# Grouped attention by pairs of heads on array halves, its result with features on partitions, and six V tiles in the odd layer

**Profile.** The page is one execution under the profiler, slowest core; times in us unless marked ns, Lnnn a source line. Parts: engine busy times, 40 slices in busy tenths (PEclk is TensorE's granted clock), DMA queues, the critical chain, the costliest instruction groups (busy, mean ns, idle before and its releaser), DMA issues.

```text
span 2577.7 us, 31491 instructions
## 1 busy us (share of the span) xinstructions
PE 2116.2 (82%) x13112; PEld 1061.2 (41%) x13112; DVE 702.1 (27%) x1245; ACT 442.5 (17%) x993; POOL 162.1 (6%) x147
## 2 busy tenths in 40 slices
PE   5997999963776967999999986999999477777774
PEld 0643666643776432333333323554674122222221
DVE  0106332259767251111111112000581500000001
ACT  1113221166520010000000002000460000000001
POOL 0000000021111000111111000000000000000000
PEclk9998999985757988999999998999999699999997
DMA  8225432014112336999999973210212499999996
GB/s 339 88 98 185 148 115 81 9 35 131 65 35 99 139 140 238 369 394 388 390 399 383 395 302 107 62 48 0 103 38 99 163 415 414 414 414 414 414 414 237
DMA packets 113315, 562.21 MB, mean 218 GB/s; under 512 B 13424, under 2 KB 26224, under 8 KB 64032
## 3 DMA queue, kind: packets, MB, share of 16 engines
q1 hardware_dynamic: 102080, 522.55, 51.9%
q0 software_dynamic: 9776, 32.48, 4.6%
q10 hardware_dynamic: 1328, 5.24, 0.5%
HBM read 530.77 MB, written 29.46 MB: 217 GB/s over the span
## 4 chain that ended last, share of the span: by engine, by line
PE 63%; DMA 22%; DVE 9%; ACT 3%; issue 2%; SPq 1%; POOL 0%; DVEq 0%; ACTq 0%; POOLq 0%
PE ps L1805 15%; DMA work_sb<-expert_w_up 7%; PE ps L1569 5%; PE ps L1813 5%; DMA work_sb<-expert_w_gate 5%; DMA work_sb<-expert_w_down 5%; PE ps L458 4%; PE ps L2069 4%; PE ps L754 3%; PE ps L643 2%; PE ps L2047 2%; PE ps L2056 2%; PE ps L241 2%; DMA ring_sb<-expert_w_up 2%; DMA ring_sb<-ada_w 2%
## 5 line engine op out<-in xcount | busy, mean ns | idle before, releaser
L1805 PE MATMUL ps<-work_sb 128*32 128x512 f32 (+1 forms) x2304 | 364.9, 600 | 74.9 <-DMA work_sb<-expert_w_gate 33.4
L1805 PE MATMUL ps<-ring_sb,work_sb 128*32 128x512 f32 (+1 forms) x2304 | 362.1, 601 | 65.4 <-DMA ring_sb<-expert_w_up 28.6
L1805 PEld LDWEIGHTS ps<-work_sb 128*32 128x32 f32 (+1 forms) x2304 | 114.5, 120 | 307.6 <-issue 307.2
L1805 PEld LDWEIGHTS ps<-ring_sb,work_sb 128*32 128x32 f32 (+1 forms) x2304 | 108.2, 120 | 290.9 <-issue 273.1
L1913 DVE TENSOR_TENSOR work_sb<-ps,work_sb 128x512 f32<-128x512 f32 x32 | 20.6, 686 | 658.0 <-PE ps L1813 330.0
L1569 PE MATMUL ps<-ring_sb,work_sb 128*128 128x512 f32 x320 | 137.9, 593 | 2.5 <-DVE work_sb L2185 1.7
L1884 ACT ACTIVATE work_sb<-ps 128x1024 f32<-128x1024 f32 x16 | 16.4, 1023 | 607.3 <-PE ps L1805 307.8
L241 PE MATMUL ps<-ring_sb,sT_sb 128*32 128x512 f32 x384 | 97.0, 649 | 26.5 <-DMA ring_sb<-ada_w 26.4
L458 PE MATMUL ps<-ring_sb,work_sb 128*128 128x512 f32 (+1 forms) x288 | 105.9, 530 | 0.9 <-DVE work_sb L353 0.9
L1964 POOL DMA_INDIRECT hl_rows<-work_sb x32 | 45.6, 1425 | 965.3 <-DVE work_sb L1927 869.1
L1813 PE MATMUL ps<-work_sb 128*32 128x512 f32 x768 | 100.6, 592 | 0.0
(11 more groups left out here) (360 smaller groups left out, 2642.7 us busy)
## 6 DMA issues: line engine op xcount, KB each, us to landing
work_sb<-expert_w_gate SPq DMA_DIRECT2D x64, 1024.0 KB, 11.3
ring_sb<-expert_w_gate SPq DMA_DIRECT2D x64, 1024.0 KB, 9.8
ring_sb<-expert_w_up SPq DMA_DIRECT2D x64, 1024.0 KB, 15.7
work_sb<-expert_w_up SPq DMA_DIRECT2D x64, 1024.0 KB, 14.7
ring_sb<-expert_w_down SPq DMA_DIRECT2D x64, 1024.0 KB, 13.6
work_sb<-expert_w_down SPq DMA_DIRECT2D x64, 1024.0 KB, 13.6
ring_sb<-ada_w SPq DMA_DIRECT2D x96, 512.0 KB, 4.8
ring_sb<-wout SPq DMA_DIRECT2D x16, 512.0 KB, 6.4
```

The source lines that it names most:

```text
L1805: mm = pe.matmul(ps[g:g + wide, bank + n, :], lat_src[:, k, g:g + wide], us[e][:, n * 512:(n + 1) * 512], start=(k == 0), stop=(k == KT - 1))
```

**Timings so far.**

| What | us |
|---|---|
| median of 3 runs | 2576.67 |
| profiled execution, its time / its span | 2579.55 / 2577.7 |
| stretch 268 to 414 (768-key items): TensorE busy of 146.00 | 145.66 |
| the same stretch: VectorE / ScalarE busy | 55.66 / 40.36 |
| an item of 256 keys, start to start (245.11 to 247.39) | 2.28 |
| one maximum over 768 keys / one exponential over them | 0.957 / 0.900 |
| one accumulator read after an exponential | 0.193 |
| one copy of 128x512 out of PSUM, VectorE / ScalarE | 0.680 / 0.587 |
| start of the output transposes / of the output projection | 837.8 / 846.6 |
| stretch 1725 to 1822 (V projection): TensorE busy of 97.00 | 96.94 |

**Computes.**

```python
def attend_gqa(q, keys, vals):          # 8 query heads, 2 key/value heads, 64 wide
    s = jnp.einsum('bqhgd,bkhd->bhgqk', q, keys).astype(F32)
    p = jax.nn.softmax(s, axis=-1).astype(vals.dtype)
    return jnp.einsum('bhgqk,bkhd->bqhgd', p, vals)
...
    # even layer: latent queries see context and latent keys (768), context queries the 256 context keys
    y_lat = jnp.concatenate([gated_out(o_lat_a, pl[1], out_norm_g), o_lat_b], axis=-1) @ w_out
...
    # odd layer: q, k and v of all tokens, then a window of 8 grid rows and 16 columns beside the context keys
    p = (a @ w_in).reshape(bn, n, 3, C_HEADS, HEAD_DIM)
```

**Modification.** Grouped attention goes by pairs of heads, one of each kv head, 24 pairs in all. Queries of the two heads lie on the two partition halves (QT), without zeros, and each head's scores contract over 64 rows in one half of the array. A pair's scores fill three PSUM banks, which are held once. The second 256 scores of head 0 go to a bank that head 1 also writes, behind a semaphore (`gq_half`); head 0's exponential is split in two, whose sums are added later. In the values matmul V is stationary (64 columns for each head, in its half of the array) and P moves, so that the result has features on partitions. Reciprocal sums are spread over partitions by matmuls against the identity (`spread`), copied to SBUF and multiplied in. The result lies as the output projection wants it: six DMAs move it to YT during DeltaNet, four of the eight column blocks are transposed instead of eight, and the rows of w_out are permuted to match. In the odd layer the two 64-row edges of V share one tile, as two matmuls on column halves, so six tiles are projected instead of seven; the zero halves are set by memset.

```diff
-        wout0=a["even_w_out"][0],
+        wout0=c(a["even_w_out"][0][np.concatenate([np.arange(512), 512 + perm])]),
...
-        QTP = region(16200, 8 * TOK, "p (s t) -> p s t", s=8)
+        QT = region(16200, 4 * TOK, "p (c t) -> p c t", c=4)
...
-                nc.vector.tensor_copy(QTP[0:64, 0::2, tt * P:(tt + 1) * P],
-                                      ps[0:64, 2 * (tt % 2), :].rearrange("p (s n) -> p s n", s=4)).then_inc(bqt_dve, 1)
+                nc.vector.tensor_copy(QT[:, :, tt * P:(tt + 1) * P],
+                                      ps[:, 2 * (tt % 2), :].rearrange("p (c n) -> p c n", c=4)).then_inc(bqt_dve, 1)
...
+        def exps(n, j=None):
+            return 2 * n + max(n - 4 * CT, 0) + (j or 0)
+        SCORES = ps[:, 0:3, :].rearrange("p b n -> p (b n)")
         def gqa_pe(pe):
             pe.wait_ge(bqt_dve, NT)
             pe.wait_ge(bqt_act, NT)
             def scores(n):
-                if n >= 2:
-                    pe.wait_ge(gq_exp, n - 1)
-                b, q = 2 * (n % 2), QTP[:, n % 8, n // 8 * P:(n // 8 + 1) * P]
-                mm = pe.matmul(ps[:, b, 0:min(512, keys(n))], q, KTB[:, 0:min(512, keys(n))], start=True, stop=True)
-                if keys(n) > 512:
-                    mm = pe.matmul(ps[:, b + 1, 0:keys(n) - 512], q, KTB[:, 512:keys(n)], start=True, stop=True)
+                if n >= 1:
+                    pe.wait_ge(gq_exp, exps(n))
+                tt, c = n // 4, n % 4
+                if short(n):
+                    parts = [(0, 0, 0, CTX), (1, 2, 0, CTX)]
+                else:
+                    parts = [(0, 0, 0, 512), (1, 1, 0, 256), (1, 2, 256, 512), (0, 1, 512, 256)]
+                for e, bank, first, width in parts:
+                    col = 256 if (e, bank) == (1, 1) else 0
+                    if (e, bank) == (0, 1):
+                        pe.wait_ge(gq_half, n - 4 * CT + 1)
+                    mm = pe.matmul(ps[:, bank, col:col + width], QT[half(e), c, tt * P:(tt + 1) * P],
+                                   KTB[half(e), first:first + width], start=True, stop=True)
+                    if (e, bank) == (1, 1):
+                        mm.then_inc(gq_half, 1)
                 mm.then_inc(gq_s, 1)
+            def turn(n):
+                for e in range(2):
+                    pe.wait_ge(gq_exp, exps(n, e + 1))
+                    if n >= 1:
+                        pe.wait_ge((gq_ptd, gq_pta)[e], n)
+                    for i in range(2 if short(n) else 4):
+                        tr = pe.transpose(ps[:, 3 + e, i * P:(i + 1) * P], PB[:, n % 2, e, i * P:(i + 1) * P], IDENT)
+                    tr.then_inc(gq_tr, 1)
+                if short(n):
+                    return
+                pe.wait_ge(gq_exp, exps(n, 3))
+                if n % 4 == 0:
+                    pe.wait_ge(hd_rb, n // 4)
+                for e in range(2):
+                    for i in range(2):
+                        tr = pe.transpose(ps[:, 5, (2 * e + i) * P:(2 * e + i + 1) * P],
+                                          PB[:, n % 2, e, (4 + i) * P:(5 + i) * P], IDENT)
+                tr.then_inc(gq_tr, 1)
             def values(n):
-                nk, kv = keys(n) // P, n % 2
+                tt, c, nk = n // 4, n % 4, CT if short(n) else NT
+                pe.wait_ge(gq_ptd, n + 1)
                 pe.wait_ge(gq_pta, n + 1)
-                pe.wait_ge(gq_ptd, n + 1)
+                if c == 0 and tt >= 1:
+                    pe.wait_ge(gq_o, tt)
+                for i in range(nk):
+                    for e in range(2):
+                        mm = pe.matmul(ps[half(e), 6, c * P:(c + 1) * P], VB[:, i, e * HD:(e + 1) * HD],
+                                       PT[:, n % 2, e, i * P:(i + 1) * P], start=(i == 0), stop=(i == nk - 1))
+                mm.then_inc(gq_pv, 1)
+            def spread(tt):
+                pe.wait_ge(gq_rinv, tt + 1)
+                pe.wait_ge(gq_ptd, 4 * tt + 4)
+                for c in range(4):
+                    for e in range(2):
+                        i = 8 * tt + 2 * c + e
+                        mm = pe.matmul(ps[half(e), 5, c * P:(c + 1) * P], bc(RINV[:, i:i + 1], [P, HD]), IDENT,
+                                       start=True, stop=True)
+                mm.then_inc(hd_r, 1)
+            scores(0)
+            for n in range(PAIRS):
+                if n + 1 < PAIRS:
+                    scores(n + 1)
+                turn(n)
+                if n >= 1:
+                    values(n - 1)
                 if n % 8 == 0 and n >= 8:
-                    pe.wait_ge(gq_o, n // 8)
-                for c in range(nk):
-                    mm = pe.matmul(ps[:, 6, n % 8 * HD:(n % 8 + 1) * HD], PT[:, n % 2, c * P:(c + 1) * P],
-                                   VB[:, c, kv * HD:(kv + 1) * HD], start=(c == 0), stop=(c == nk - 1))
-                mm.then_inc(gq_pv, 1)
-            scores(0)
-            for n in range(ITEMS):
-                if n + 1 < ITEMS:
-                    scores(n + 1)
-                pe.wait_ge(gq_exp, n + 1)
-                if n >= 1:
-                    pe.wait_ge(gq_pta, n)
-                    pe.wait_ge(gq_ptd, n)
-                nk = keys(n) // P
-                for c in range(nk):
-                    bank, col = (4 + c // 4, c % 4 * P) if nk > 2 else (4 + c, 0)
-                    tr = pe.transpose(ps[:, bank, col:col + P], PB[:, n % 2, c * P:(c + 1) * P], IDENT)
-                tr.then_inc(gq_tr, 1)
-                if n % 16 == 0 and n >= 16:
-                    pe.wait_ge(rows_ok, 3 + n // 16)
+                    pe.wait_ge(rows_ok, 3 + n // 8)
                 if n == 0:
                     pe.wait_ge(g_act, 1)
                     pe.wait_ge(g_rowT, 1)
-                ada_matmuls(pe, 1, n, 7)
-                if n >= 1:
-                    values(n - 1)
-            values(ITEMS - 1)
+                landed(pe, ada_at(1, 2 * n))
+                landed(pe, ada_at(1, 2 * n + 1))
+                ada_matmuls(pe, 1, 2 * n, 7)
+                ada_matmuls(pe, 1, 2 * n + 1, 7)
+                if n % 4 == 3:
+                    spread(n // 4)
+            values(PAIRS - 1)
         def gqa_dve(dve, step):
-            def copy_p(n):
-                dve.wait_ge(gq_tr, n + 1)
+            def maxima(n):
+                dve.wait_ge(gq_s, n + 1)
+                if n >= 2:
+                    dve.wait_ge(gq_exp, exps(n - 1))
+                for e in range(2):
+                    i = 2 * (n % 2) + e
+                    src = ps[:, 2 * e, 0:CTX] if short(n) else SCORES[:, TOK * e:TOK * e + TOK]
+                    nc.vector.tensor_reduce(NEGM[:, i:i + 1], src, AX, ALU.max, negate=True).then_inc(gq_max, 1)
+            def turned(n):
+                dve.wait_ge(gq_tr, exps(n, 1))
                 if n >= 2:
                     dve.wait_ge(gq_pv, n - 1)
-                m = 512 if keys(n) > CTX else P
-                nc.vector.tensor_copy(PT[:, n % 2, 0:m], ps[:, 4, 0:m]).then_inc(gq_ptd, 1)
-            def tile_out(tt):
-                dve.wait_ge(gq_exp, 8 * tt + 8)
-                nc.vector.reciprocal(RINV[:, 8 * tt:8 * tt + 8], RSUM[:, 8 * tt:8 * tt + 8]).then_inc(gq_rinv, 1)
-                dve.wait_ge(gq_rinv, tt + 1)
-                dve.wait_ge(gq_pv, 8 * tt + 8)
-                nc.vector.tensor_tensor(
-                    YC[:, tt, 512:1024].rearrange("p (e s d) -> p s e d", e=2, d=HD),
-                    ps[:, 6, :].rearrange("p (s e d) -> p s e d", e=2, d=HD),
-                    bc(RINV[:, 8 * tt:8 * tt + 8].rearrange("p (s e) -> p s e", e=2).unsqueeze(3), [P, 4, 2, HD]),
-                    ALU.mult).then_inc(gq_o, 1)
-            for n in range(ITEMS + 1):
-                if n < ITEMS:
-                    dve.wait_ge(gq_s, n + 1)
-                    if n >= 2:
-                        dve.wait_ge(gq_exp, n - 1)
-                    nc.vector.tensor_reduce(NEGM[:, n % 2:n % 2 + 1],
-                                            ps[:, 2 * (n % 2):2 * (n % 2) + 2, :].rearrange("p b n -> p (b n)")[:, 0:keys(n)],
-                                            AX, ALU.max, negate=True).then_inc(gq_max, 1)
-                if n >= 1:
-                    copy_p(n - 1)
-                if n >= 9 and n % 8 == 1:
-                    tile_out(n // 8 - 1)
-                if n >= 1 and n % 16 == 0:
-                    ada_rows_dve(dve, 1, n // 16 - 1, 7)
-            tile_out(NT - 1)
+                if short(n):
+                    nc.vector.tensor_copy(PT[:, n % 2, 0, 0:CTX], ps[:, 3, 0:CTX]).then_inc(gq_ptd, 1)
+                else:
+                    nc.vector.tensor_copy(PT[:, n % 2, 0, 0:512], ps[:, 3, :])
+                    dve.wait_ge(gq_tr, exps(n, 3))
+                    nc.vector.tensor_copy(PT[:, n % 2, :, 512:TOK], ps[:, 5, :].rearrange("p (e n) -> p e n", e=2))                         .then_inc(gq_ptd, 1)
+            def inverse(tt):
+                dve.wait_ge(gq_exp, exps(4 * tt + 4))
```

(250 more changed lines are left out.)

15 lines of the change are left out of this document (7 added, 8 removed).

**Estimate beforehand.** TensorE was taken as the limit where the change acts. Long pairs 31 us, short pairs 8, spreads -6, output transposes 4 and V projection 13 sum to 50 us saved, giving 2526 us, range 2508 to 2550.

**Effect.** Run time went down by 2.8%.

The changed kernel takes 2505.59 us (median of 4 runs, 2502.44 to 2506.29); the ratio to the kernel before is 0.9717, with a 95% interval of 0.9699 to 0.9735. That is 72 us less than the 2577.49 us measured beside it, faster than the range that was predicted (2508 to 2550).

What follows compares the result with a forecast made beforehand.

Steps and rivals of the forecast that it cites:

- Transposes and modulation stay at 3.5 us: In a 768-key pair on TensorE, transposes and modulation matmuls keep their time of 3.5 us, in a pair of 7.0 us.
- the two halves: Grouped attention: two heads overlap on array halves; a 768-key pair's scores take 2.0 us, values 1.5, scaled from the odd layer.
- The 2.0 us allowed for the order of the score matmuls: 768-key pair: 512 columns of head 0, then 256 of head 1, overlap less well, so 2.0 us instead of 1.6.
- the single score buffer: Grouped attention: a loop of scores, two maxima and the last two exponentials of about 6 us, just below the 7.0 us pair.
- The slower outcome that the prediction named: Halves do not overlap and TensorE waits for exponentials: pair 10.7 us, 28 lost against 19 gained, about 2586; slower by over 0.3%: 0.02.
- the short pairs: Eight 256-key pairs in grouped attention go from 4.56 to about 3.6 us, 8 us in all.
- the V projection: Odd layer, on the chain throughout: one of seven tiles, 13.7 us, less about half a microsecond of split copies, saves 13 us.
- The forecast for grouped attention: 31 us from 16 long pairs (1.9 us each) and 8 from eight short pairs, less 6 for spreads.
- the spreads: Six spreads in grouped attention, each like a value group of the odd layer, give back 6 us.
- The output transposes and what waits for them: Between grouped attention's end and the output projection: half of the transposes go, which saves about 4 us.
- the gains reach the end: What follows starts on these stages' results, so their gains, 50 us in sum, should shift the end.

**Why the prediction was wrong.**

The main cause of the measured 72 us is TensorE work that used to run one after the other and now runs at the same time in separate parts of the array, in three places: the two heads of a pair on two halves, the two modulation units on four 32-column strips, and two 64-row edges of V on two column halves. Taken out one at a time, the first costs the changed kernel 40 us, the second 25 us and the third 10 us (13 in its own stage). The prediction saw the first and the third, and missed the second. It forecast 50 us, so the time came out below its range.

**The step that failed.** The forecast of a long pair of heads says: "Transposes and modulation stay at 3.5 us." They took 2.46 us: transposes 1.46, much as the 1.50 of two items before, and modulation 1.00. The modulation did not stay: in the old kernel each head's item carried one modulation unit, two 32-column matmuls of 512 columns, for 0.98 us. The new loop goes by pairs, so it issues two units back to back, one on strips 0 and 1 and the next on strips 2 and 3 (`q = 2 * (i // 3) + a`, with `i` changing by 3 from an even to an odd unit). The two go in 1.00 us, not in 1.96. With the two units set apart in the changed kernel, and the same work in all, a pair went from 5.74 to 6.71 us and the kernel took 2534.59 us, its ratio to the kernel before 0.9815 instead of 0.9717: 25 us lost. With the units paired alone in the old kernel it took 2552.89 us, ratio 0.9887: a gain of 29 us (24 to 35), with two items at 7.77 us instead of 8.93. So the gain belongs to the order of the issue and not to the new way of doing attention. By rows, 24 pairs times 0.97 us is 23 us, as much as the 22 us between forecast and result; the other misses below nearly cancel.

The Trainium skill, "TensorE: Matmul & The Clock Gate", section "Part 3: Packing small matmuls — row/col tiling", says that matmuls in different 32-column tiles run concurrently, with three such tiles of 512 columns measured at 2.38 times the speed of one after the other. The traces here agree: four strips side by side take 1.00 us, and two and two take 1.96 us.

**What held: the two halves.** The prediction took a pair's scores at 2.0 us and its values at 1.5; they are 1.82 and 1.46. With both heads put on the same half, the kernel took 2547.72 us (ratio 0.9874), with scores at 2.77 and values at 2.76 us: 2.25 us in each long pair, and 40 us in all, hang on the overlap. The 2.0 us allowed for the order of the score matmuls (512 columns of one head, then the other's) was a size that no row gave. The scores do take more than 1.6 us, to which the odd layer's group would scale, so they overlap less well; that the order is the cause was not tried.

**What held: the single score buffer does not bind.** In one pair of the changed kernel the scores start at 266.28 us and the last exponential's sum is read at 271.51; the next scores start at 272.02:

```profile
266.28 1.89 PE L649 MATMUL ps<-work_sb 64*128 64x512 f32 x8
...
271.31 0.20 ACT L783 ACTIVATION_READ_ACCUMULATOR work_sb<-ps,work_sb 128x1 f32 x1
...
272.02 1.89 PE L649 MATMUL ps<-work_sb 64*128 64x512 f32 x8
```

The loop of 5.23 us is just inside the 5.74 us of TensorE's own work; the forecast had about 6 inside 7. From 259 to 355 us TensorE is busy for 95.30 of 96.00 us. The slower outcome that the prediction named, a pair of 10.7 us without overlap because TensorE waits for the exponentials, is not what happens: with both heads on one half a pair takes 7.99 us, and with the two modulation units one after the other it would be about 8.96, an estimate from these rows. The sum for that outcome also counted too much gain: it kept 8 us of the short pairs and 13 us of the V projection, which hang on overlap too.

**What held, with sizes.** The forecast for grouped attention was 33 us (31 in the 16 long pairs of 768 keys, 8 in the 8 short ones of 256, 6 given back by the spreads, the matmuls that lay the reciprocal sums over partitions). By rows it is 16 x 3.19 = 51 us in the long pairs and 8 x 1.76 = 14 in the short ones, less 6 spreads of about 1.0 us each, 59 us. From the first grouped scores to the convolution it is 56 us (181.3 to 125.3), 23 more than forecast, and the missed overlap of the units is 23 us. Some 1.6 of the 3 us between 59 and 56 lie in the first pairs: TensorE had waited 1.58 us for exponentials, and its granted clock is 0.69 from 234 to 236 us and 0.50, the level of 1.2 GHz, from 236 to 238; two units take 1.86 us there. In the kernel before the clock is 1.00 from 233 to 240 us. The stage also starts 1.7 us earlier than before, which was not forecast.

The output transposes and what waits for them went from 8.75 to 5.65 us, 3.1 us where 4 were forecast. Half of the 48 transposes went, but more than half of their time stayed. In both kernels TensorE has waited 19.2 us before them. In the changed kernel the granted clock is then 0.50 from 780.1 to 784 us, where 19 of the 24 that are left start, mostly 0.21 us apart; in the kernel before it is 0.50 at first too but 1.00 from 842 us on, and most of the later transposes start 0.11 us apart. The V projection went from 97.1 to 84.1 us, 13.0 as forecast; with seven tiles put back the stage took 97.1 us again and the kernel 2518.24 us.

**What held: the gains reach the end.** Between the convolution and the output transposes the gain stays at 57.7 us; from the output projection to the V projection, with the first mixture of experts between them, it goes from 60.8 to 59.5 us; between the odd layer's scores and the end from 72.5 to 73.2 us.

**What to carry to other kernels.**

When a change regroups a loop, price again also the work that it only carries along: what lands back to back may fall on separate strips of TensorE and overlap, or may cease to. Look at the output partitions of each small matmul and its neighbour in the order of issue; here one unit on two strips took 0.98 us between full-width work, and two units on four strips took 1.00. After such a gain, compare the next loop with the new period: here the score loop of 5.23 us would, as an estimate, stop a pair from going much below 5.74.

**What the hardware showed that was not expected.**

- Four 32-column strips at once: 1.00 us for four fp32 matmuls of 512 columns, against 0.98 for two. The overlap of the last two is all but free.
- A break between full-width work and 32-column work costs something of its own. In the old kernel with the units paired, the item without modulation takes 3.29 us (332.94 to 336.23), 1.18 less than the 4.47 of an item with one unit, though the unit takes 0.98: the transposes before the unit's place went from 0.75 to 0.65 us and the values after it from 1.39 to 1.29. That is about 0.1 us on either side. The Trainium skill, "TensorEngine Tiling (Array Packing)", section "Tiling Modes", says that a change of tiling mode drains the engine; these rows agree, and put the two changes at about 0.2 us together. That the drain is what takes this time was not tried by itself.
- The halves do not overlap equally well in both groups: the scores gain a factor of 1.52 (2.77 to 1.82 us), with 512 columns of one head issued before the other's, and the values, which alternate heads at every 128 columns, 1.89 (2.76 to 1.46 us). There are two candidates for the difference, and neither was tried: the order, and a wait inside the scores, whose last 256 columns go to a bank that the other head also writes. In the changed kernel the weight load (PEld) before those columns waits 0.46 us for an earlier score matmul in each of 14 long pairs; the view of waits, 266 to 352 us, with the sum, the count and the longest:

```profile
PEld ps L649 <- PE ps L649: 6.5, 14, 0.5
```
